# Inverting sixteen unit triangular matrices: blocks of 8 by substitution, then four doubling levels

**Profiler page.** The page is one execution under the profiler, slowest core; times in us unless marked ns, Lnnn a source line. Parts: engine busy times, 40 slices in busy tenths (PEclk is TensorE's granted clock), DMA queues, the critical chain, the costliest instruction groups (busy, mean ns, idle before and its releaser), DMA issues.

```text
span 1181.4 us, 20845 instructions
## 1 busy us (share of the span) xinstructions
PE 1094.8 (93%) x7586; PEld 1002.1 (85%) x7586; DVE 844.0 (71%) x1508; ACT 596.3 (50%) x1018; POOL 84.6 (7%) x99
## 2 busy tenths in 40 slices
PE   3999799899999999976899999999999897999996
PEld 3998799799999889975799999888867686999885
DVE  4895787677888877795489888566778645556554
ACT  4556232455656545436476666555444644445542
POOL 0103142110000000110000000001100100000000
PEclk9998898999999999986999999999999988999998
DMA  8474243168666785990456665644422124666551
GB/s 255 125 213 146 89 143 108 37 215 249 190 188 190 242 277 176 313 345 2 163 158 179 178 182 186 204 140 124 126 71 72 36 75 122 179 180 208 190 185 53
DMA packets 216592, 192.46 MB, mean 163 GB/s; under 512 B 6801, under 2 KB 194321, under 8 KB 216401
## 3 DMA queue, kind: packets, MB, share of 16 engines
q1 hardware_dynamic: 206832, 159.49, 44.9%
q0 software_dynamic: 8512, 31.99, 7.7%
q10 hardware_dynamic: 1184, 0.14, 0.1%
HBM read 190.55 MB, written 1.05 MB: 162 GB/s over the span
## 4 chain that ended last, share of the span: by engine, by line
PE 62%; issue 18%; DVE 10%; DMA 4%; ACT 4%; POOL 1%; DVEq 0%; SPq 0%; POOLq 0%; ACTq 0%
PE ps L539 17%; PE ps L541 17%; PE ps L540 17%; DVE wL L1785 2%; DMA modw<-in_w_mod_t 2%; PE ps L768 1%; DMA raw<-in_a_w_in 1%; PE ps L933 1%; PE ps L754 1%; DMA raw<-in_f_w_up 1%; PE ps L738 1%; DVE cv L1807 1%; ACT wH L1102 1%; PE ps L911 1%; PE ps L823 1%
## 5 line engine op out<-in xcount | busy, mean ns | idle before, releaser
L1785 DVE TENSOR_TENSOR wL<-raw,wH 128x1024 fp32r<-128x1024 f32 x298 | 355.4, 1221 | 117.1 <-ACT wH L1102 115.3
L1102 ACT ACTIVATE wH<-raw 128x1024 fp32r<-128x1024 f32 x298 | 309.4, 1058 | 230.8 <-PE ps L541 206.8
L539 PE MATMUL ps<-yH,wH 128*128 128x256 f32 x704 | 199.1, 283 | 0.3 <-DVE wL L1785 0.3
L540 PE MATMUL ps<-yL,wH 128*128 128x256 f32 x704 | 198.3, 282 | 0.0
L541 PE MATMUL ps<-yH,wL 128*128 128x256 f32 x704 | 198.3, 282 | 0.0
L539 PE MATMUL ps<-xH,wH 128*128 128x256 f32 x512 | 146.5, 286 | 2.4 <-DVE xL L1785 2.3
L540 PE MATMUL ps<-xL,wH 128*128 128x256 f32 x512 | 145.8, 285 | 0.0
L541 PE MATMUL ps<-xH,wL 128*128 128x256 f32 x512 | 145.7, 285 | 0.0
L539 PEld LDWEIGHTS ps<-yH,wH 128*128 128x128 f32 x704 | 132.7, 188 | 0.5 <-DVE wL L1785 0.5
L540 PEld LDWEIGHTS ps<-yL,wH 128*128 128x128 f32 x704 | 132.7, 188 | 0.1
L541 PEld LDWEIGHTS ps<-yH,wL 128*128 128x128 f32 x704 | 132.7, 188 | 0.0
(11 more groups left out here) (385 smaller groups left out, 1873.8 us busy)
## 6 DMA issues: line engine op xcount, KB each, us to landing
raw<-in_f_w_up SPq DMA_DIRECT2D x88, 512.0 KB, 4.7
raw<-in_w_ff SPq DMA_DIRECT2D x64, 512.0 KB, 4.1
modw<-in_w_mod_t POOLq DMA_DIRECT2D x48, 512.0 KB, 5.2
raw<-in_f_w_down SPq DMA_DIRECT2D x44, 512.0 KB, 4.3
raw<-in_a_w_in SPq DMA_DIRECT2D x32, 512.0 KB, 4.9
raw<-in_w_in SPq DMA_DIRECT2D x22, 512.0 KB, 3.8
raw<-in_w_kv SPq DMA_DIRECT2D x16, 512.0 KB, 4.8
raw<-in_a_w_out SPq DMA_DIRECT2D x8, 512.0 KB, 4.2
```

Source lines behind the costliest of these rows:

```text
L539: mm(o, l[0], r[0], start=first, stop=False, skip_group_check=check)
L540: mm(o, l[0], r[1], start=False, stop=False, skip_group_check=check)
L1102: fn(wH[:, c % SPLIT], raw[:, c % RAW], ACT.Copy).then_inc(hi_done, 1)
L1785: return tt(o, x, hi.bitcast(F32), ALU.subtract)
```

**Timings so far.**

- median of 3: 1186.64 us
- profiled execution: 1183.16 us, span 1181.4 us
- TensorE busy: 1094.8 us (93%)
- VectorE busy: 844.0 us (71%)
- ScalarE busy: 596.3 us (50%)
- GpSimd busy: 84.6 us (7%)
- chain that ended last: PE 62%, issue 18%, DVE 10%, DMA 4%, ACT 4%, POOL 1%

**Reference program.**

```python
# delta rule, per head (8) and chunk; m is strictly lower triangular
m   = where(strict, einsum("id,jd->ij", k * beta, k) * decay, 0)
uw  = triangular_solve(m + eye, concat([v * beta, k * beta * exp(gcum)]), lower=True, unit_diagonal=True)
attn_qk = einsum("id,jd->ij", q, k) * decay
# last layer: six vectors of 1024 from a 1024 x 6144 matrix
mod = silu(c) @ w_mod + b_mod
sh1, sc1, g1, sh2, sc2, g2 = split(mod, 6)      # g1, g2 gate the residuals
```

**Change tried.** The matrices' 8 x 8 diagonal blocks are inverted first. GpSimd keeps the blocks only (times a mask), VectorE packs them into 128 x 16 x 8, seven TensorE products with selection matrices lay out row k of every block, VectorE substitutes for all blocks at once, and spreads the result back into T_. Four levels, from blocks of 8 on, follow. The front has another order: VectorE makes the arguments of the lower decays instead of GpSimd; the queries' squares and sums come after the z blocks; the products of q and k come last. The sums of the modulation leave the front, tiles 30 to 47 go through a second ring and are summed during "down1" and "ff2", and the two gates are spread over the partitions by a store and a load through memory instead of TensorE products in "wo_b". The constants lose four of 13 tiles.

```diff
-LEVELS = 6
+LEVELS = range(3, 7)
+MOD_LATE = 30
+MODS_WITH = {"down0": (1, 3, 4, 5, 7, 9, 10, 11, 13, 15, 17), "down1": (0, 1, 3, 5, 7, 9, 11, 13, 15, 17), "ff2": range(2, 18, 2)}
...
# TensorE
+            def small_rows():
+                pe.wait_ge(a8_dve, 4)
+                pe.wait_ge(sel_pool, 1)
+                pe.wait_ge(tok_act, 2)
+                for k in range(7, 0, -1):
+                    o = (k - 1) % 4 * P
+                    last = mm(ps[AUX + (k - 1) // 4][:, o:o + P], sel[:, k - 1], a8.rearrange("p x j -> p (x j)"),
+                              start=True, stop=True)
+                    if k in (5, 1):
+                        last.then_inc(sel_pe, 1)
-                query_sums()
                 for g in range(4):
                     row(g)
                 z(0)
...
                 z(1)
-                for g in range(4):
-                    pe.wait_ge(m_dve, g + 1)
-                    turn(g, AUX + g).then_inc(mt_pe, 1)
-                for g in range(4):
-                    pe.wait_ge(mt_act, g + 1)
-                    products(g, 0).then_inc(kq_pe, 1)
-                z(2)
-                pe.wait_ge(silu_done, 12)
-                for q in range(6):
-                    to_tok(q)
-                z(3)
+                turns_of((0, 1))
+                z(2)
+                turns_of((2, 3))
+                pe.wait_ge(silu_done, 12)
+                for q in range(4):
+                    to_tok(q)
+                small_rows()
+                to_tok(4)
+                to_tok(5)
+                z(3)
+                query_sums()
+                pe.wait_ge(dbl_dve, 4)
+                pe.wait_ge(exp_act, 4)
+                for g in range(4):
+                    if g == 3:
+                        pe.wait_ge(q_eps, 1)
+                    products(g, 0).then_inc(kq_pe, 1)
...
# TensorE, wo_b
-            token_major("wo_b", X, gate_rows)
+            token_major("wo_b", X, lambda j: turn_added("wo_b", j))
...
# VectorE
+                def small(g):
+                    dve.wait_ge(a8_pool, g + 1)
+                    nc.vector.tensor_reduce(a8[:, 4 * g:4 * g + 4], U_[:, 4 * g:4 * g + 4].rearrange("p x (b j) -> p x j b", j=8),
+                                            AX, ALU.add).then_inc(a8_dve, 1)
+                def small_inverse():
+                    rows = [None] + [ps[AUX + (k - 1) // 4][:, (k - 1) % 4 * P:((k - 1) % 4 + 1) * P].rearrange("p (x j) -> p x j", j=8)
+                                     for k in range(1, 8)]
+                    dve.wait_ge(sel_pe, 1)
+                    dve.wait_ge(pool_s, 2)
+                    st.do(stt(t8[:, :, 0:7], rows[7][:, :, 0:7], K_["neg7"], rep(K_["eye8"][:, 0:7], 16), ALU.mult, ALU.add))
+                    for k in range(6, 0, -1):
+                        if k == 4:
+                            dve.wait_ge(sel_pe, 2)
+                        st.do(tt(d8[:, :, 0:k], rows[k][:, :, 0:k], bc(t8[:, :, k], k), ALU.mult))
+                        st.do(tt(t8[:, :, 0:k], t8[:, :, 0:k], d8[:, :, 0:k], ALU.subtract))
+                    for g in range(4):
+                        o = T_[:, 4 * g:4 * g + 4].rearrange("p x (b j) -> p x b j", j=8)
+                        x = t8[:, 4 * g:4 * g + 4].unsqueeze(2).broadcast_to([P, 4, 16, 8])
+                        m = K_["band8"].unsqueeze(1).unsqueeze(3).broadcast_to([P, 4, 16, 8])
+                        dve.wait_ge(mt_pe, g + 1)
+                        tt(o, x, m, ALU.mult).then_inc(dbl_dve, 1)
                 for g in range(4):
...
                     tt(AT[:, q4], four(ps[AUX + g][:]), bc(gc[:, q4], P), ALU.subtract).then_inc(diff_dve, 1)
-                ahead(0, U("z"))
-                dve.wait_ge(cond_ready, 1)
-                mod_sums(2)
-                dve.wait_ge(mod_used, 2)
+                    dve.wait_ge(diff_dve, g + 1)
+                    tt(U_[:, q4], rep(K_["low"], 4), AT[:, q4], ALU.subtract).then_inc(arg_dve, 1)
+                lo(0, 8, U("z") + SPLIT)
+                key_sums(0)
+                system(0)
+                system(1)
+                lo(0, 8, U("z") + SPLIT + 1)
+                key_sums(1)
+                system(2)
+                system(3)
+                small(0)
+                small(1)
+                lo(0, 8, U("z") + SPLIT + 2)
+                small(2)
+                small(3)
+                lo(0, 8, U("z") + SPLIT + 3)
+                small_inverse()
+                ahead(0, U("z") + 4)
...
-                    st.do(tt(T_[:, q4], T_[:, q4], rep(join[:, 0], 4), ALU.mult))
-                    tt(T_[:, q4], T_[:, q4], rep(ident, 4), ALU.add).then_inc(dbl_dve, 1)
...
-                mod_sums(3)
                 ahead(0, U("z") + 6)
...
# GpSimd
+            def gate_store(g):
+                pool.wait_ge(gate_dve, g + 1)
+                pool.dma_start(gate_hbm[g].rearrange("(p k) -> p k", p=P), gate_cols[:, g]).then_inc(gate_out, 16)
+            def gate_load(g, o):
+                pool.wait_ge(gate_out, 16 * g + 16)
+                pool.dma_start(o[:], gate_hbm[g:g + 1].partition_broadcast(P).rearrange("p a n -> p (a n)")).then_inc(gate_in, 16)
...
-                pool.wait_ge(diff_dve, g + 1)
-                ptt(U_[:, part], four_of(cst[:, CONSTS["low"][0]:CONSTS["low"][0] + P]), AT[:, part], ALU.subtract).then_inc(pool_s, 1)
+            for g in range(4):
+                pool.wait_ge(m_dve, g + 1)
+                o, i = (y[:, 4 * g:4 * g + 4].rearrange("p x (b j) -> p x b j", j=8) for y in (U_, T_))
+                ptt(o, i, band8.unsqueeze(1).unsqueeze(3).broadcast_to([P, 4, 16, 8]), ALU.mult).then_inc(a8_pool, 1)
```

More of the change, by code:

```diff
@@ L90 @@
 _c = 0
-for _name, _count in (("ident", P), ("ones", P), ("tri", P), ("low", P), ("upT", P), ("join", 7 * P), ("join1T", P)):
+for _name, _count in (("ident", P), ("ones", P), ("tri", P), ("low", P), ("upT", P), ("join", 4 * P),
+                      ("band8", 16), ("eye8", 8), ("neg7", 1)):
     CONSTS[_name] = (_c, _count)
@@ L372, in build @@
         q_eps = sem("q_eps")
+        sel_pool = sem("sel_pool")
+        a8_pool = sem("a8_pool")
+        a8_dve = sem("a8_dve")
+        sel_pe = sem("sel_pe")
+        arg_dve = sem("arg_dve")
+        up_exp = sem("up_exp")
         k_scale = sem("k_scale")
@@ L599, in token_major @@
                 turns(pe, BLOCKS[name][1], body)
[L601 to L612, removed]
             def down(name, count):
@@ L678, in query_sums @@
                     pe.wait_ge(q_sq, 1)
-                    pe.wait_ge(g_dve, 5)
-                    sq = T_[:].rearrange("p (h t) n -> p h (t n)", t=TT)
+                    pe.wait_ge(tok_act, 6)
                     for t in range(TT):
                         for n in range(8):
-                            last = mm(ps[7][:, 32 + 8 * t + n:33 + 8 * t + n], sq[:, n, t * P:(t + 1) * P],
-                                      K_["ones"][:, 0:1], start=True, stop=True)
+                            o = (8 * t + n) * 32
+                            last = mm(ps[7][:, o:o + 32], tok[:, t, n], K_["ones"][:, 0:32], start=True, stop=True)
                     last.then_inc(q_ss, 1)
@@ L712, in products, with turns_of @@
                     return last
+                def small_rows():
[8 more added lines that the diff above has]
+                            last.then_inc(sel_pe, 1)
                 def z(j):
                     token_block(bank("z", 0, j), 0, U("z") + 2 * j, X)
-                query_sums()
+                def turns_of(groups):
+                    for g in groups:
+                        pe.wait_ge(m_dve, g + 1)
+                        turn(g, AUX + g).then_inc(mt_pe, 1)
                 for g in range(4):
@@ L741, in delta_pe @@
             def delta_pe():
-                pe.wait_ge(tok_act, 6)
-                for l in range(LEVELS):
+                for e, l in enumerate(LEVELS):
+                    final = l == LEVELS[-1]
                     for g in range(4):
-                        pe.wait_ge(dbl_dve, 8 * l + g + 1)
+                        pe.wait_ge(dbl_dve, 8 * e + g + 1)
+                        if e == 0:
+                            pe.wait_ge(at_dve, g + 1)
                         for x in range(4 * g, 4 * g + 4):
                             o = ps[AUX + g][:, (x % 4) * P:(x % 4 + 1) * P]
-                            if l == LEVELS - 1:
+                            if final:
                                 last = mm(o, MT[:, x], T_[:, x], start=True, stop=True)
                             else:
-                                last = mm(halves(o[:, 0:64], l + 1, None), MT[:, x], halves(T_[:, x], l + 1, 0), start=True, stop=True)
+                                last = mm(halves(o[:, 0:64], l, None), MT[:, x], halves(T_[:, x], l, 0), start=True, stop=True)
                         last.then_inc(dbl_pe, 1)
                     for g in range(4):
-                        if l == 0 and g == 0:
+                        if e == 0 and g == 0:
```

(130 more changed lines are left out.)

89 lines of the change are left out of this document (55 added, 34 removed).

**Predicted.** The prediction took a chain through one 16-matrix inversion, front then levels, to bound the kernel where the change acts. It summed 18 + 12 + 3 = 33 us and predicted 1152 us, range 1139 to 1167 us.

**Effect.** New time over old: 0.9694, so faster.

The changed kernel takes 1150.03 us (median of 4 runs, 1147.73 to 1155.66) against 1187.22 us beside it: a ratio of 0.9694, with a 95% interval of 0.967 to 0.9717. That is 37.2 us less.

A forecast was written before the change was run, and what follows sets the result against it.

The forecast's parts named there:

- two levels less: In the 16-matrix inversion: two of six levels removed, 2 x 8.9 = 18 us, at the price of the last ones.
- the front: From the last projected rows to the start of the levels, mostly waiting: about 12 us gained, after the substitution's visible cost.
- gates and constants: Two gate rows leave the wo_b block and the constants shrink: about 3 us more.
- the substitution: Added on VectorE in the front: about 8 us by estimate, next to TensorE's last z block, perhaps 3 us showing.
- the late sums: Modulation sums moved to the later down projections, claimed to meet a VectorE that is not the limit; no gain stated.
- query squares and sums: First on the front's chain for 1.9 + 4.2 us; taking them off it gains 6 us.
- decay arguments: In the front: GpSimd's 10.4 us replaced by four more VectorE operations under the z products, about 5 us won.
- five sums moved, about 4 us: Five sums moved out of the front at 1.3 us each, of which about 4 us lie on the chain.
- The strongest way to the other side: Late sums stall VectorE in the last two down projections, substitution open on the chain: all gain lost, near 1195 us.

**Why the time was forecast rightly, and where its reasons were not.**

The forecast was 1152 us, made of 18 us for two levels less, 12 us for the front, and 3 us for gates and constants; the measured time is 1150.03 us, 37.2 us under the kernel before. The largest term, the two levels, held in size and in cause. The others did not hold as they were reasoned: the front lost a wait that the forecast did not name, the substitution cost nothing instead of 3 us, and the late sums, given no term of their own, were the second largest gain when measured alone. So that the time came within 2 us is in part luck. (The sum of 33 us leads to 1153.6 us, not quite to the 1152 us stated.)

**Two levels less: right, and the main cause.** The forecast took 2 x 8.9 us from the last three levels in the trace. Running two more levels in the changed kernel cost 16.0 us (1166.08 us), and leaving two levels out of the kernel before, with the eight sums in them moved on, gained 22.4 us (1165.57 against 1188.01 us); in its trace, the stretch with the levels was 17.7 us shorter. So the shorter inversion makes 16 to 22 of the 37 us, with intervals of 4 to 5 us to either side. A plain level measured 8.8 us; the four that are left take 9.6 us each, since the sums that stand in them now set their pace.

**The front, 12 us: near in size, wrong in cause.** The levels start 8.5 us earlier in the changed kernel's trace, and 12.3 us earlier in that of the kernel with two more levels, which has the same front. The forecast gave 6 us to the query squares and sums that were to leave the head of the chain and 5 us to the decay arguments that went from GpSimd to VectorE. The squares never left: ScalarE still makes them where it did (before: 1.9 us from 96.30 us), as the changed kernel's timeline shows:

```profile
96.25 1.91 ACT L1289 ACTIVATE tok<-feat 128x2048 f32<-128x2048 f32 x1
```

With the sums back at the head and the arguments back on GpSimd, the changed kernel took 1148.82 us against 1150.03 us, no more than with the moves. The sums cost TensorE about the same wherever they stand (3.8 us at the head, 3.5 us at the end), and the arguments were made beside z products that TensorE had to run anyway. They had been the links of the chain as it was written, not what the front lacked time for. That was a wait further on: VectorE stood 10.05 us for a weight split ahead of the key sums, and TensorE then 6.9 us for the scaled matrices. Moving that split and two sums behind the scaling, alone, took the kernel before from 1187.06 to 1176.59 us. GpSimd's arguments did stand at the head of this wait, since ScalarE's half of the split came after the decays; but the order of the program made it a wait, as that move removed it with the arguments still on GpSimd. Whether faster arguments alone would have shortened it was not run. The forecast had read this stretch only as "five sums moved, about 4 us".

**The substitution: hidden, not 3 us.** The forecast let 3 us of its 8 us show. VectorE's operations of the changed kernel, in order of time:

```profile
130.36 0.33 DVE L2093 SCALAR_TENSOR_TENSOR b<-ps,cst 128x112 f32<-128x112 f32 x1 [0.80 <-PE ps L725]
...
133.82 0.19 DVE L2098 TENSOR_TENSOR b<-b 128x16 f32<-128x16 f32 x1
134.05 4.11 DVE L2104 TENSOR_TENSOR T_<-b,cst 128x512 f32<-128x512 f32 x4
138.09 2.35 DVE L1840 TENSOR_TENSOR wL<-raw,wH 128x1024 fp32r<-128x1024 f32 x2
142.34 0.17 DVE L2128 TENSOR_SCALAR sm<-ps 128x16 f32<-128x16 f32 x1 [1.90 <-PE ps L690]
```

The 13 small steps take 3.7 us and the spreading 4.1 us; the four reductions before them take 4.2 us, so VectorE spends 12.0 us on it, not 8. The spreading ends at about 138.1 us, while TensorE is in the last z block until 138.8 us and in the query sums until 142.3 us: the substitution had some 4 us of room, as read from the trace. With the query sums at the head of the front instead, that room is gone: the substitution then ended at 142.1 us, together with the last z block, and the kernel took no longer (1148.82 us).

**Gates and constants, 3 us: right for the gates, nothing for the constants, and the late sums were worth far more.** The gate products out of wo_b gave 3.4 us in every trace (half a block took 5.76 instead of 9.19 us); the smaller constants gave nothing (the first z tile is split at 95.60 instead of 95.65 us). What the forecast didn't have is the rest of what came with them. The late sums (18 of the 48 modulation tiles summed in down1 and ff2, with the gates through memory) alone took the kernel before from 1188.01 to 1170.60 us. Of that, the v and q blocks make 3 to 4 us, where VectorE had waited 5.0 us for tiles of w_mod ahead of the weight splits, and ScalarE 8.8 us for tiles of the q weights (without these transfers alone the kernel took 1183.17 against 1185.87 us; which of the two waits counted is not shown). The gates in wo_b make 3.4 us, and the three down projections 2.8 us. About half of the 17.4 us is not explained. The clock may hold a part of it: the banded attention took between 48.9 and 55.0 us over the ten traces of these kernels, 48.9 us at a granted clock of 0.83 and 53.4 us at 0.74. Only kernels with the late sums had the short form, in two of their five traces, so that they cause it is not shown. What the late sums are worth inside the whole change was not measured.

**The strongest way to the other side** was that the late sums and the gates through memory stall VectorE in the last two down projections, while the substitution stands open on the chain. The substitution did not, and the sums cost next to nothing there: the three down projections took 202.5 us in the changed kernel against 201.8 us. The stall by the late gate exists at the end, at 2.3 us instead of the whole gain. The first two rows are the changed kernel's (VectorE by line, 1130 to 1150 us: busy us, mean ns, idle before), the third the same line before:

```profile
L1952 DVE TENSOR_TENSOR stage<-ps,gate 128x512 f32<-128x512 f32 x4 | 4.4, 1109 | 6.4 <-DMA gate<-gate_rows 6.4
L1954 DVE TENSOR_TENSOR h<-h,stage 128x512 f32<-128x512 f32 x4 | 2.8, 691 | 0.1
```

```profile
L1893 DVE TENSOR_TENSOR stage<-ps,gate 128x512 f32<-128x512 f32 x4 | 2.8, 688 | 5.8 <-PE ps L541 5.7
```

From the last weight split, VectorE starts there after 8.0 us (1130.64 to 1138.65) instead of 7.3 us (1160.61 to 1167.88), since the gate comes later than the products, and the four products with it take 4.4 us instead of 2.8 us.

**What stays open.** Measured alone, the three parts add to 22.4 + 17.4 + 10.5 = 50.3 us, more than the 37.2 us of all together. 3.5 us of the gap are the down projections, which the late sums alone made shorter (199.0 us) and the whole change did not (202.5 us); the 2.3 us lost at the end are in both. The rest was not followed.

**What to carry to other kernels.**

A chain of waits names the links, not what they are worth: before a link's time is counted as gain, ask what the engine that sets the end has to do meanwhile, and look for waits of an engine on work that nobody needs yet (10 us behind one split here, 10.5 us for moving four lines). Price a repeated unit by its plain repetitions (8.8 us a level) and it holds. Work spread into the idle time of an engine is not free where it waits for transfers ahead of what the limiting engine needs.

**What was unexpected of the hardware.**

**VectorE stands still behind a GpSimd operation that started first.** The sums in the levels take 1.23 us alone. The changed kernel, GpSimd's and VectorE's timelines:

```profile
160.09 1.91 POOL L1758 TENSOR_TENSOR tok<-tok,sm 128x1024 f32<-128x1024 f32 x1
165.27 1.91 POOL L1758 TENSOR_TENSOR tok<-tok,sm 128x1024 f32<-128x1024 f32 x1
174.13 2.36 POOL L1763 TENSOR_TENSOR zs<-zs,rows_a 128x1024 f32<-128x1024 f32 x1
```

```profile
160.49 2.60 DVE L1862 CUSTOM_DVE_ANT_0 cv<-modw,gate 128x1024 f32<-128x1024 f32 x1
163.13 1.23 DVE L1862 CUSTOM_DVE_ANT_0 cv<-modw,gate 128x1024 f32<-128x1024 f32 x1
165.61 2.66 DVE L1862 CUSTOM_DVE_ANT_0 cv<-modw,gate 128x1024 f32<-128x1024 f32 x1
174.53 3.05 DVE L1862 CUSTOM_DVE_ANT_0 cv<-modw,gate 128x1024 f32<-128x1024 f32 x1
```

Each long sum ends 1.09 us after the GpSimd operation it fell into (162.00 and 163.09, 167.18 and 168.27, 176.49 and 177.58 us): it made hardly any headway until that one was done. The lower arguments on VectorE, next to GpSimd's upper ones, take 1.27 us against 0.68 us for the operation from PSUM of the same size; in the kernel with the split moved, a product of two SBUF operands of this size took 0.69 us at 134.39 us, where GpSimd stood idle. The Trainium skill, "SBUF — State Buffer", section "SBUF: two separate sides", says that a VectorE operation with two SBUF inputs and a GpSimd operation that reads SBUF share a port pair as an exclusive lock for a whole instruction; the trace agrees, with 1.09 us left to run in each of these three cases.

**A strided read costs VectorE half as much again.** The gate is read at every eighth fp32 element, and 128 x 512 elements take 1.06 us or more instead of 0.69 us; no run changed the stride alone. The Trainium skill, "SBUF — State Buffer", section "Door 1: The DMA port swizzle", says that consecutive accesses to the same 16-byte line of SBUF go at full rate, and that crossing to a new line costs; the trace agrees in direction, 1.06 against 0.69 us.

**The clock fell behind waits and behind the query sums, and not always alike.** In the front before, the granted clock stood at 0.5 (1.2 GHz of 2.4) from 128.7 to 138.9 us, while and after TensorE waited for the scaled matrices, and from 101.4 to 108.2 us, from the end of the query sums on, with only 0.5 us of waits ahead of it. In the changed kernel it stood at 0.5 from 128.8 to 132.2 us, behind two waits of 1.3 and 0.4 us, and from 142.5 to 145.9 us, right behind the query sums and without a wait. The kernel with two more levels runs the same front: there the clock stayed at 1.00, and the front took 46.3 us from 97.5 us on instead of 50.1 us. One stretch, the banded attention, was granted 0.74 in the changed kernel and 0.83 in the kernel with the two moves of the front undone, which runs the same program there. The rows are the busy times by stretch (us, PE, PEld, DVE, ACT, POOL, granted clock, DMA share, GB/s), first of the changed kernel:

```profile
496.99:550.37 53.38, 34.51 (x239) 29.97 (x240) 27.26 (x98) 24.39 (x81) 2.32 (x4) 0.74 0.23 79
```

And of the one with the moves undone:

```profile
494.71:543.62 48.91, 31.34 (x239) 27.09 (x240) 27.26 (x97) 24.40 (x81) 2.31 (x4) 0.83 0.20 64
```

VectorE's and ScalarE's work is the same to 0.01 us, and the stretch differs by 4.5 us. Times of one kernel lie up to 11.7 us apart (1142.99 to 1154.65 us).
